# A hybrid encoder trunk on eight cores: copies, squares, V's first tiles and loads in another order, and attention pairs without projections ahead of a head's last transposes

## Chip, cores and metric

One Trainium2 chip, all 8 of its cores. Each core computes one sequence of a batch of 8 and does not talk to the others. The time is device microseconds of the slowest core. TensorE is called PE here, ScalarE ACT, VectorE DVE, GpSimd POOL and SyncE SP.

## The reference, cut to what matters

Two layers, each on x of shape (2048, 1024) per core:

```python
h = rms_norm(x, pre_g)
z = h @ w_in      # q, k, v, g_a | p_in, g_b | s_u, s_v, g_c, each 512 wide
o = diff_attention(q, k, v, lam)      # 4 heads, two maps each, chunk-causal
y_a = rms_norm(o, subln_g) * (1.0 - lam_init)
y_b = multi_scale_pool(p_in, ...)     # trailing means minus the frame, linear map
y_c = spatial_gating(s_u, s_v, ...)   # gelu(u) * (W_s LN(gelu(v)) + b)
ys = stack([y_a, y_b, y_c]) * silu(stack([g_a, g_b, g_c]))
branch = einsum('bsnw,nwd->bsnd', ys, w_branch)
merged = sum(sigmoid(h @ w_merge + b_merge) * branch, axis=n)
x = x + rms_norm(merged @ w_out, post_g)
```

`diff_attention` is (softmax(q1 k1^T) - lam softmax(q2 k2^T)) v, with a mask by chunks of 64 positions.

## The kernel before

It is written by engine: each engine runs its own program in order, and semaphores join them. X stays in SBUF as 16 tiles of 128 rows. A layer goes through these stages.

1. **Normalise, V, gate.** `x_squares(l, t)` on ACT sums the squares of a tile, `x_rstd` on POOL makes its rsqrt (two small operations), `x_scaled` on DVE writes the scaled tile to XS (4 slots), `tr(l, t, b)` on PE makes 8 transposes into bank b, and `tr_out(l, t)` on ACT copies that bank to HT, the transposed activations. `v_tile(t)` on PE is 8 matmuls of V for tile t and needs `tr_out` of its tile; `ga_block` then projects the gate of attention. In layer 0 this stage begins the kernel: X comes by 16 transfers on SP's queue, V's weights by POOL's. In layer 1, tiles 0 to 7 were scaled and transposed in the merge stage of layer 0; x_squares of 8 to 15 are done during the last output projection of layer 0, and tiles 8 to 15 are transposed between V's tiles, all in bank 1, each as soon as the copy before it has emptied the bank.
2. **Attention.** `ITEMS` are 160 (head, query block of 512, key tile of 128, r), r >= 0 on the diagonal. PE issues in pairs: `scores` of items g+2 and g+3, `weighted` of g and g+1, and behind the pair what `BACKGROUND[g]` holds, at most one unit: half of a projection of Q or K (4 matmuls) or a transposition `te_unit` of a finished block; both use bank 7. ACT does one exponential per item. DVE empties the banks, and works through `COMBINE[g]`, the parts 0 to 6 by which a finished block n is divided by its sums, subtracted, squared, summed and scaled to ONB (part 6 needs an rsqrt from POOL). Per head there are blocks of 4, 8, 12 and 16 items; the last item of block 3 is 39, of block 7 79, of block 11 119, of block 15 159. Table entries count items from a block's last one.
3. **Pooling and SGU branches**, with PE at projections nearly throughout.
4. **Merge**, in two halves `hf` of 1024 rows: 8 columns `c` of gates and branches per half, with one weight block C each (C1_1 is the one for half 1, column 1), then 8 output tiles `tl` with two weight blocks. Per output tile ACT squares (`out_squares`), POOL makes the rsqrt (`out_rstd`), DVE scales both halves and adds the upper one to X, and POOL adds the lower one (`add_lower`).

Weights go through a ring of 3 slots. `load()` on POOL issues the next block in a fixed order of blocks, after a wait until PE has finished with the block three before. POOL does this in order with its other work, so a load also waits for what stands ahead of it in POOL's program.

Of the kernel before, what the change touches and what calls it, by code (L numbers as in the profile page):

```python
# [11 lines left out]
L = 2  # L12
T = 2048
D = 1024
NT = 16
# [35 lines left out]
BACKGROUND = [[] for _ in ITEMS]  # L51
_halves = [("QK", h, u, k0) for h, u in LATER_QK for k0 in (0, 4)]
LATE = set(range(0, len(ITEMS), 2))
_turns = [(_g + (13, 11, 9, 9)[_n % 4], ("TE", _n // 4, _n % 4, 0)) for _n, _g in enumerate(BLOCK_END[:-1])]
for _g in range(0, len(ITEMS), 2):
    if _turns and _turns[0][0] <= _g + 1 and (not _halves or _halves[0][3] == 0):
        BACKGROUND[_g].append(_turns.pop(0)[1])
    elif _halves:
        BACKGROUND[_g].append(_halves.pop(0))
# [4 lines left out]
COMBINE = [[] for _ in range(len(ITEMS) + 16)]  # L64
for _n, _g in enumerate(BLOCK_END):
    for _part, _at in enumerate(((4, 4, 5, 6, 9, 9, 11), (3, 3, 4, 5, 6, 7, 9), (1, 1, 2, 3, 4, 5, 7),
                                 (1, 1, 2, 5, 5, 6, 8))[_n % 4]):
        COMBINE[_g + _at].append((_n, _part))
for _parts in COMBINE:
    _parts.sort()  # L70
# [152 lines left out]
def pe_program(nc, M, S, B, last_use):  # L223
# [41 lines left out]
    def tr(l, t, b):  # L265

        PT = PS[:, b, :].bitcast(BF16).rearrange("p (k n) -> p k n", k=8)
        pe.wait_ge(S.xs, 16 * l + t + 1)
        open_bank(("TR", l, t), b)
        for k in range(8):  # L270
            ins = pe.transpose(out=PT[:, k, :], in_=M.XS[:, t % 4, k * 128:(k + 1) * 128], identity=M.IDENT[:])  # L271
        filled(ins, ("TR", l, t))

    pe.wait_ge(S.ident, 16)
    for l in range(L):
# [16 lines left out]
                proj_fm(held["GA"], c * 128, tb, ("GA", l, c, tb), c)  # L292
        if l == 0:

            for t in range(3):
                tr(l, t, 6 + t % 2)
            for t in range(NT):
                v_tile(t)
                if t + 3 < NT:
                    tr(l, t + 3, 6 + (t + 3) % 2)  # L300
            for tb in range(4):
                ga_block(tb)
        else:

            for t in range(NT):
                v_tile(t)
                if 1 <= t <= 8:
                    tr(l, t + 7, 1)
            for tb in range(4):
                ga_block(tb)  # L310
# [165 lines left out]
        for hf in range(2):  # L476
# [37 lines left out]
            for tl in range(8):  # L514
                t = hf * 8 + tl
# [14 lines left out]
def act_program(nc, M, S, B):  # L530
# [32 lines left out]
    def tr_out(l, t):  # L563
        b = wait_full(("TR", l, t))
        PT = PS[:, b, :].bitcast(BF16).rearrange("p (k n) -> p k n", k=8)
        drain(act.copy(out=M.HT[:, :, t * 128:(t + 1) * 128], in_=PT), b)
# [3 lines left out]
    for l in range(L):  # L570
        def ga_block(tb):
            for c in range(4):
                b = wait_full(("GA", l, c, tb))
                drain(act.activation(out=M.YA[:, c, tb * 512:(tb + 1) * 512], in_=PS[:, b, :], func=AF.Silu), b)
        if l == 0:
            for t in range(16):
                x_squares(l, t)
                if t >= 2:
                    tr_out(l, t - 2)
            tr_out(l, 14)  # L580
            tr_out(l, 15)
        else:
            for t in range(8, 16):
                tr_out(l, t)
        for tb in range(4):
            ga_block(tb)

        act.wait_ge(S.lam, 4 if l == 0 else 7)
        act.activation(out=M.ST[:, 4:8], in_=M.ST[:, 0:4], func=AF.Exp).then_inc(S.lam_exp, 1)
        for g, (h, qb, kt, r) in enumerate(ITEMS):  # L590

            c0 = 128 * max(r, 0)
            b = wait_full(("S", l, g))
            drain(act.activation(out=M.PTB[:, g % 4, :, c0:512], in_=PS[:, b - 1:b + 1, c0:512], func=AF.Exp,  # L594
                                 scale=0.125), b)

        act.wait_ge(S.const, 2 * l + 2)

        def pm_out(ui):
            g, hp = POOL_UNITS[ui]  # L600
            for j in range(2):
                p = 2 * ui + j
                b = wait_full(("PM", l, ui, j))
                if p >= 2:
                    act.wait_ge(S.yb, 16 * l + p - 1)
                drain(act.activation(out=M.TMPB[:, j, :], in_=PS[:, b, :], func=AF.Identity, scale=pp(l, 28 + g),  # L606
                                     bias=M.ST[:, 10 + g:11 + g]), b)
        for ui, (g, hp) in enumerate(POOL_UNITS):
            for j in range(2):
                c0 = 16 + 16 * hp + j * 512  # L610
                b = wait_full(("PIN", l, ui, j))
                if ui >= 2:
                    act.wait_ge(S.pl, 8 * l + ui - 1)
                ins = act.copy(out=M.PIN[:, hp, c0:c0 + 512], in_=PS[:, b, :])
                if hp == 0 and j == 1:

                    if ui >= 1:
                        act.wait_ge(S.pl, 8 * l + ui)
                    ins = act.copy(out=M.PIN[:, 1, 16:32], in_=PS[:, b, 496:512])
                drain(ins, b)  # L620
            for j in range(2):
                tb = 2 * hp + j
                b = wait_full(("GB", l, ui, j))
                drain(act.activation(out=M.YB[:, g, tb * 512:(tb + 1) * 512], in_=PS[:, b, :], func=AF.Silu), b)
            if ui > 0:
                pm_out(ui - 1)
        pm_out(7)


        act.wait_ge(S.yb, 16 * (l + 1))  # L630
        for t in range(NT):
            b = wait_full(("SV", l, t))
            drain(act.activation(out=M.GV[:, t, :], in_=PS[:, b, :], func=AF.Gelu), b)

        def gc_su(u):
            if u < 16:
                tb, c = u // 4, u % 4
                b = wait_full(("GC", l, u))
                drain(act.activation(out=M.YC[:, c, tb * 512:(tb + 1) * 512], in_=PS[:, b, :], func=AF.Silu), b)
            else:  # L640
                s = u - 16
                b = wait_full(("SU", l, s))
                if s >= 2:
                    act.wait_ge(S.ycp, 16 * l + s - 1)
                drain(act.activation(out=M.TMPC[:, s % 2, :], in_=PS[:, b, :], func=AF.Gelu), b)

        for u in range(32):
            gc_su(u)


        before = None

        act.wait_ge(S.yc, 16 * (l + 1))
        for hf in range(2):
            if hf == 1:
                act.wait_ge(S.pss, 16 * l + 8)
            for c in range(8):
                if hf == 1 and l + 1 < L:
                    x_squares(l + 1, c)
                for tbl in range(2):  # L660
                    for n in range(3):
                        b = wait_full(("G", l, hf, c, tbl, n))
                        if before is not None:
                            pb, pn = B.at[("BR", l) + before + (n,)]
                            act.wait_ge(S.drained[pb], pn)
                        drain(act.activation(out=M.GT[:, n, :], in_=PS[:, b, :], func=AF.Sigmoid, bias=pp(l, n * 8 + c)), b)  # L666
                    before = (hf, c, tbl)
                if hf == 1 and l + 1 < L:
                    tr_out(l + 1, c)

            for n in range(3):
                pb, pn = B.at[("BR", l) + before + (n,)]
                act.wait_ge(S.drained[pb], pn)
            for tl in range(8):
                t = hf * 8 + tl
                b = wait_full(("WO", l, t, 1))
                if tl > 0:
                    act.wait_ge(S.pss, 16 * l + t)
                if hf == 1 and l + 1 < L and tl >= 3:
                    act.wait_ge(S.ss, 16 * (l + 1) + t - 2)  # L680
                act.activation(out=M.JUNK, in_=PS[:, b - 1:b + 1, :], func=AF.Square,  # L681
                               accum_out=M.PSS[:, t:t + 1]).then_inc(S.pss, 1)
                if hf == 1 and l + 1 < L:
                    if tl >= 2:
                        x_squares(l + 1, t - 2)
            if hf == 1 and l + 1 < L:
                x_squares(l + 1, 14)
                x_squares(l + 1, 15)
    act.wait_ge(S.xp, 16 * L)
    act.dma_start(out=M.y_d[T - 128:T, 0:512], in_=M.X[:, NT - 1, 0:512]).then_inc(S.out, 16)  # L690

# [277 lines left out]
def pool_program(nc, M, S, B, last_use):  # L969
# [42 lines left out]
    def out_rstd(l, t):  # L1012
        pool.wait_ge(S.pss, 16 * l + t + 1)
        rsqrt(M.PR, M.PMS, M.PSS, t, D, (S.pms, 16 * l + t + 1), S.pr)
# [9 lines left out]
    for l in range(L):  # L1024
# [59 lines left out]
        for hf in range(2):  # L1084
# [17 lines left out]
            for tl in range(8):  # L1102
                t = hf * 8 + tl
                if tl > 0:
                    add_lower(l, t - 1)
                out_rstd(l, t)
                if tl == 7:

                    load()
                    load()  # L1110
                if hf == 1 and l + 1 < L and tl >= 2:
                    x_rstd(l + 1, t - 2)
# [117 lines left out]
```

## Time and profile before

| | |
|---|---|
| timed runs, median (lowest to highest of 3) | 1463.32 us (1462.84 to 1463.69) |
| the profiled execution's own time | 1462.14 us |
| its span, core 0 | 1461.0 us |
| spans of cores 0 to 7 | 1461.0, 1457.2, 1456.1, 1460.2, 1455.8, 1460.6, 1460.3, 1457.2 |
| granted clock of PE, mean, cores 0 to 7 | 0.994 to 0.996 |
| PE busy | 1374.7 us (94%) |
| DVE, ACT, POOL busy | 720.0 (49%), 654.1 (45%), 482.5 (33%) |
| chain that ended last, by engine | PE 76%, DVE 8%, issue 7%, POOL 4%, ACT 3%, DMA 2% |

The span runs from the first to the last instruction of core 0, the slowest; the execution's own time is 1.1 us more. The chain is the series of steps that ended last, each followed back to what released it. The profile's lines say which line of the kernel an instruction comes from: L258 is a V tile (and other token-major projections), L271 a transpose of X, L323 a projection of Q or K, L340 a transpose of ONB, L357 scores, L377 weighted sums, L487 gates in the merge, L561 squares of X, L566 the copy to HT, L594 the exponentials, L726 the scaled tile, L780 the copy out of bank 7, L819 ONB, L999 a weight load, L1018 POOL's sum.

### The profile page before, as it was taken

How to read it: one execution, taken by the hardware profiler on the slowest of the kernel's cores; microseconds unless marked ns; L12 is line 12 of the kernel's file. 1: busy time of each engine (PE TensorE's matmuls, PEld its weight loads, DVE VectorE, ACT ScalarE, POOL GpSimd, SP SyncE). 2: the span in 40 equal slices, each digit the busy share in tenths (PEclk: the TensorE clock that was granted, in tenths of full speed). 3: DMA queues.
4: the chain of work that ended last, by engine and by line, in shares of the span. 5: the costliest groups of instructions: out<-in, count | busy, mean ns of one | idle time of the engine just before them, and what ended most of it. 6: DMA issues, size and time to landing. Idle time of an engine off the chain costs nothing.

```text
span 1461.0 us, 25687 instructions; the slowest of 8 cores (1455.8 to 1461.0 us)
## 1 busy us (share of the span) xinstructions
PE 1374.7 (94%) x8586; PEld 682.1 (47%) x8736; DVE 720.0 (49%) x1089; ACT 654.1 (45%) x920; POOL 482.5 (33%) x554
## 2 busy tenths in 40 slices
PE   4999989899999999999979999988999999999997
PEld 2545555544444444444444455554444444444443
DVE  3526666685742225333461466666776322252225
ACT  5547767644332223333442577775543322222222
POOL 2301110145453335443540001111464433453335
PEclk9999999999999999999989999999999999999999
DMA  8500101203234352643330001101033243465442
GB/s 242 122 16 16 30 4 28 52 1 59 37 59 82 65 76 48 112 83 62 59 65 15 16 16 30 30 11 42 6 53 66 40 90 65 70 169 98 90 65 116
DMA packets 23854, 88.05 MB, mean 60 GB/s; under 512 B 2480, under 2 KB 11184, under 8 KB 17840
## 3 DMA queue, kind: packets, MB, share of 16 engines
q0 software_dynamic: 17104, 65.62, 26.6%
q1 hardware_dynamic: 6336, 19.99, 3.9%
q8 instruction: 75, 1.23, 0.3%
q10 hardware_dynamic: 288, 0.79, 0.2%
q14 instruction: 51, 0.42, 0.1%
HBM read 143.62 MB, written 8.39 MB: 104 GB/s over the span
## 4 chain that ended last, share of the span: by engine, by line
PE 76%; DVE 8%; issue 7%; POOL 4%; ACT 3%; DMA 2%; DVEq 0%; POOLq 0%; SPq 0%; ACTq 0%
PE PS L487 22%; PE PS L251 16%; PE PS L505 11%; PE PS L258 7%; PE PS L377 6%; PE PS L323 5%; PE PS L357 3%; PE PS L523 3%; ACT PTB L594 2%; DMA X<-x 1%; POOL X L1018 1%; POOL OR L1051 1%; DVE OT L960 1%; POOL ST L1006 1%; PE PS L271 1%
## 5 line engine op out<-in xcount | busy, mean ns | idle before, releaser
L487 PE MATMUL PS<-HT,RING 128*128 128x512 bf16 x1505 | 339.9, 379 | 3.7 <-DMA RING<-w_c 2.1
L594 ACT ACTIVATE PTB<-PS 128x1024 bf16<-128x1024 f32 (+1 forms) x320 | 267.4, 894 | 110.6 <-PE PS L357 63.3
L942 DVE TENSOR_TENSOR M<-PS,GT 128x512 f32<-128x512 f32 x192 | 132.5, 691 | 326.5 <-PE PS L505 229.0
L251 PE MATMUL PS<-HT,RING 128*128 128x512 bf16 x1251 | 281.1, 379 | 1.5
L666 ACT ACTIVATE GT<-PS,VPP 128x512 bf16<-128x512 f32 x192 | 131.4, 686 | 320.8 <-PE PS L487 320.8
L487 PEld LDWEIGHTS PS<-HT,RING 128*128 128x128 bf16 x1536 | 149.7, 98 | 181.3 <-issue 2.3
L251 PEld LDWEIGHTS PS<-HT,RING 128*128 128x128 bf16 x1280 | 123.8, 98 | 143.0
L1089 POOL TENSOR_TENSOR M<-M 128x512 f32<-128x512 f32 x64 | 80.6, 1260 | 248.0 <-DVE M L942 248.0
L377 PE MATMUL PS<-VA,PTB 128*128 128x130 bf16 x2176 | 152.2, 221 | 0.1
L377 PEld LDWEIGHTS PS<-VA,PTB 128*128 128x128 bf16 x2176 | 123.9, 98 | 41.1 <-issue 38.2
L323 PE MATMUL PS<-HT,RING 128*128 128x512 bf16 x462 | 119.4, 379 | 4.2 <-DVE YA L785 1.3
L1048 POOL TENSOR_SCALAR OR<-OSS 128x4 f32<-128x4 f32 x32 | 6.1, 191 | 347.5 <-DVE OSS L814 347.5
L258 PE MATMUL PS<-RING,HT 128*128 128x512 bf16 x498 | 116.9, 387 | 0.7
L523 PE MATMUL PS<-RING,MG 128*128 128x512 bf16 x502 | 110.3, 379 | 0.7 <-issue 0.2
L357 PE MATMUL PS<-QK 64*128 64x512 bf16 (+3 forms) x640 | 96.1, 350 | 14.4 <-ACT PTB L594 12.6
L1097 POOL TENSOR_TENSOR MG<-M 128x512 bf16<-128x512 f32 x64 | 80.9, 1264 | 65.0 <-DVE M L942 65.0
L780 DVE CAST QK<-PS 128x512 bf16<-128x512 f32 x64 | 44.1, 689 | 70.7 <-PE PS L323 70.6
L523 PEld LDWEIGHTS PS<-RING,MG 128*128 128x128 bf16 x512 | 49.9, 98 | 60.7 <-issue 0.9
L258 PEld LDWEIGHTS PS<-RING,HT 128*128 128x128 bf16 x512 | 50.1, 100 | 57.2 <-issue 3.6
L1061 POOL TENSOR_TENSOR YB<-YB,TMPB 128x512 bf16<-128x512 bf16 x32 | 51.0, 1616 | 61.4 <-ACT TMPB L606 61.4
L357 PEld LDWEIGHTS PS<-QK 64*128 64x128 bf16 x640 | 29.7, 93 | 83.2 <-issue 75.0
L681 ACT ACTIVATE GT<-PS 128x1024 bf16<-128x1024 f32 x32 | 32.7, 1023 | 78.3 <-PE PS L523 78.3
(99 smaller groups left out, 1513.7 us busy)
## 6 DMA issues: line engine op xcount, KB each, us to landing
RING<-w_c POOLq DMA_DIRECT2D x32, 1152.0 KB, 10.0
RING<-w_in_p POOLq DMA_DIRECT2D x14, 1024.0 KB, 9.6
X<-x SPq DMA_DIRECT2D x16, 512.0 KB, 12.8
RING<-w_out_p POOLq DMA_DIRECT2D x8, 1024.0 KB, 11.5
y<-X SPq DMA_DIRECT2D x15, 512.0 KB, 2.6
RING<-w_in_p POOLq DMA_DIRECT2D x8, 512.0 KB, 5.3
POSTG<-post_g_rep SPq DMA_DIRECT2D x2, 512.0 KB, 9.9
PREG<-pre_g_rep ACTq DMA_DIRECT2D x1, 512.0 KB, 6.3
```

The source lines that it names most:

```text
L251: ins = pe.matmul(out=PS[:, b, :], lhsT=W[:, k, col0:col0 + 128], rhs=HT[:, k, tb * 512:(tb + 1) * 512], start=(k == 0), stop=(k == 7))
L258: ins = pe.matmul(out=PS[:, b, :], lhsT=HT[:, k, t * 128:(t + 1) * 128], rhs=W[:, k, :], start=(k == 0), stop=(k == 7))
L323: ins = pe.matmul(out=PS[:, b, :], lhsT=holder[h][:, k, col0:col0 + 128], rhs=HT[:, k, tb * 512:(tb + 1) * 512], start=(k == 0), stop=(k = ...
L357: ins = pe.matmul(out=PS[:, b0 + m, c0:512], lhsT=M.QK[rows, h % 2, 1, kt * 128:(kt + 1) * 128], rhs=M.QK[rows, h % 2, 0, qb * 512 + c0:(q ...
L377: ins = pe.matmul(out=PS[:, b, c:c + 130], lhsT=M.PTB[:, g % 4, m, j * 128:(j + 1) * 128], rhs=M.VA[:, kt, h, 0:130], start=first, stop=(r ...
L487: ins = pe.matmul(out=PS[:, b, :], lhsT=W[:, (n * 8 + k) * 128:(n * 8 + k + 1) * 128], rhs=HT[:, k, tb * 512:(tb + 1) * 512], start=(k == ...
L505: ins = pe.matmul(out=PS[:, b, :], lhsT=W[:, o:o + 128], rhs=Ys[n][:, k, tb * 512:(tb + 1) * 512], start=(k == 0), stop=(k == 3))
L523: ins = pe.matmul(out=PS[:, b, :], lhsT=M.MG[:, k, tl * 128:(tl + 1) * 128], rhs=Wo[hc][:, k, :], start=(k == 0), stop=(k == 7))
L594: drain(act.activation(out=M.PTB[:, g % 4, :, c0:512], in_=PS[:, b - 1:b + 1, c0:512], func=AF.Exp, scale=0.125), b)
L666: drain(act.activation(out=M.GT[:, n, :], in_=PS[:, b, :], func=AF.Sigmoid, bias=pp(l, n * 8 + c)), b)
L942: drain(dve.tensor_tensor(out=(M.M0, M.M1, M.M1)[n][:], in0=PS[:, b, :], in1=M.GT[:, n, :], op=ALU.mult), b)
L1097: pool.tensor_tensor(out=M.MG[:, c, tbl * 512:(tbl + 1) * 512], in0=M.M0[:], in1=M.M1[:], op=ALU.add).then_inc(S.mg, 1)
```

## The change

Six edits. (1) In the table BACKGROUND, the transposes of a head's last block are only placed if the pair before has nothing in the background; so items 50, 88 and 130 get none, the transposes of blocks 3 and 11 go from 50 and 130 to 52 and 132, that of block 7 stays at 90, and half projections behind them move back, the last from 134 to 142; transposes of the blocks in between move where the table fills differently. (2) The combine parts 3, 5 and 6 of a head's last block move from 5, 6 and 8 items after it to 2, 5 and 7. (3) PE's order in layer 0: two transposes instead of three ahead of V's tile 0, tile 1 behind it, then transposes 2 and 3, and one after each further tile. (4) ACT's order there: copies 0 and 1 directly after squares 1 and 2, then copy t-2 after square t from t = 4 on. (5) ACT's squares 14 and 15 for layer 1 stand behind copies 8 and 9 of layer 1 instead of ahead of copy 8. (6) POOL issues the first of the two loads at the last output tile of a half ahead of that tile's rsqrt instead of behind it.

```diff
--- before.py
+++ after.py
@@ -54,6 +54,9 @@
 _turns = [(_g + (13, 11, 9, 9)[_n % 4], ("TE", _n // 4, _n % 4, 0)) for _n, _g in enumerate(BLOCK_END[:-1])]
 for _g in range(0, len(ITEMS), 2):
     if _turns and _turns[0][0] <= _g + 1 and (not _halves or _halves[0][3] == 0):
+
+        if _halves and _turns[0][1][2] == 3 and BACKGROUND[_g - 2]:
+            continue
         BACKGROUND[_g].append(_turns.pop(0)[1])
     elif _halves:
         BACKGROUND[_g].append(_halves.pop(0))
@@ -64,7 +67,7 @@
 COMBINE = [[] for _ in range(len(ITEMS) + 16)]
 for _n, _g in enumerate(BLOCK_END):
     for _part, _at in enumerate(((4, 4, 5, 6, 9, 9, 11), (3, 3, 4, 5, 6, 7, 9), (1, 1, 2, 3, 4, 5, 7),
-                                 (1, 1, 2, 5, 5, 6, 8))[_n % 4]):
+                                 (1, 1, 2, 2, 5, 5, 7))[_n % 4]):
         COMBINE[_g + _at].append((_n, _part))
 for _parts in COMBINE:
     _parts.sort()
@@ -292,12 +295,14 @@
                 proj_fm(held["GA"], c * 128, tb, ("GA", l, c, tb), c)
         if l == 0:
 
-            for t in range(3):
+            for t in range(2):
                 tr(l, t, 6 + t % 2)
             for t in range(NT):
                 v_tile(t)
-                if t + 3 < NT:
-                    tr(l, t + 3, 6 + (t + 3) % 2)
+                if t == 1:
+                    tr(l, 2, 6)
+                if 1 <= t < NT - 2:
+                    tr(l, t + 2, 6 + t % 2)
             for tb in range(4):
                 ga_block(tb)
         else:
@@ -573,15 +578,21 @@
                 b = wait_full(("GA", l, c, tb))
                 drain(act.activation(out=M.YA[:, c, tb * 512:(tb + 1) * 512], in_=PS[:, b, :], func=AF.Silu), b)
         if l == 0:
+
             for t in range(16):
                 x_squares(l, t)
-                if t >= 2:
+                if t in (1, 2):
+                    tr_out(l, t - 1)
+                elif t >= 4:
                     tr_out(l, t - 2)
             tr_out(l, 14)
             tr_out(l, 15)
         else:
+
             for t in range(8, 16):
                 tr_out(l, t)
+                if t < 10:
+                    x_squares(l, t + 6)
         for tb in range(4):
             ga_block(tb)
 
@@ -683,9 +694,6 @@
                 if hf == 1 and l + 1 < L:
                     if tl >= 2:
                         x_squares(l + 1, t - 2)
-            if hf == 1 and l + 1 < L:
-                x_squares(l + 1, 14)
-                x_squares(l + 1, 15)
     act.wait_ge(S.xp, 16 * L)
     act.dma_start(out=M.y_d[T - 128:T, 0:512], in_=M.X[:, NT - 1, 0:512]).then_inc(S.out, 16)
 
@@ -1103,10 +1111,11 @@
                 t = hf * 8 + tl
                 if tl > 0:
                     add_lower(l, t - 1)
+                if tl == 7:
+
+                    load()
                 out_rstd(l, t)
                 if tl == 7:
-
-                    load()
                     load()
                 if hf == 1 and l + 1 < L and tl >= 2:
                     x_rstd(l + 1, t - 2)
```

## Rows read from the trace of the kernel before

**Rows 1.** Waits of core 0: engine, line, awaited; us in total, times, longest

```profile
PE PS L271 <- DVE YB L726: 21.7, 3, 14.4
...
PE PS L340 <- DVE QK L780: 14.1, 18, 1.3
...
PE PS L357 <- ACT PTB L594: 12.6, 32, 1.1
...
PE PS L271 <- ACT HT L566: 7.3, 1, 7.3
...
PE PS L340 <- DVE ONB L819: 4.3, 4, 1.1
...
PE PS L487 <- DMA RING<-w_c: 2.1, 1, 2.1
```

**Rows 2.** Timeline, 0 to 30 us: start, duration, engine, line, instruction [idle before]

```profile
2.35 0.54 POOL L999 DMA_DIRECT2D RING<-w_in_p  x1
...
19.06 1.01 PE L271 MATMUL PS<-IDENT,YB 128*128 128x128 bf16 x8 [3.68 <-DVE YB L726]
19.87 1.06 ACT L561 ACTIVATE GT<-X 128x1024 bf16<-128x1024 f32 x1 [3.39 <-DMA X<-x]
...
24.30 1.28 DVE L726 SCALAR_TENSOR_TENSOR YB<-X,ST,PREG 128x1024 bf16<-128x1024 f32 x1 [0.85 <-POOL ST L1006]
```

**Rows 3.** Chain that ended last, 0 to 60 us: start, duration, step

```profile
24.71 3.03 PE PS L258 x8
27.74 0.45 PE PS L271 x8
28.19 1.73 PE PS L258 x8
```

**Rows 4.** DMA issues, first microseconds: KB each, us to landing

```profile
RING<-w_in_p POOLq DMA_DIRECT2D x1, 1024.0 KB, 16.7
...
X<-x SPq DMA_DIRECT2D x1, 512.0 KB, 6.0
```

**Rows 5.** Timeline at the change of layers, 690 to 760 us

```profile
739.07 0.61 PE L271 MATMUL PS<-IDENT,YB 128*128 128x128 bf16 x8
...
746.48 1.06 ACT L561 ACTIVATE GT<-X 128x1024 bf16<-128x1024 f32 x1 [4.07 <-POOL X L1018]
```

**Rows 6.** Chain that ended last, 690 to 760 us

```profile
748.68 1.01 PE PS L271 x8
749.69 3.41 PE PS L258 x8
753.10 0.85 PE PS L271 x8
```

**Rows 7.** Windows, core 0, then core 3; the third number from the end is PE's clock

```profile
744.00:745.00 1.00, 0.00 (x0) 0.00 (x0) 0.90 (x2) 0.00 (x0) 0.85 (x3) 0.51 0.00 0
...
746.00:747.00 1.00, 0.00 (x0) 0.00 (x0) 1.00 (x1) 0.69 (x1) 0.92 (x2) 0.65 1.18 213
```

**Rows 8.** Timeline of attention in layer 0, 149 to 187 us

```profile
154.61 1.94 ACT L594 ACTIVATE PTB<-PS 128x1024 bf16<-128x1024 f32 x2 [1.30 <-PE PS L357]
...
156.50 0.38 PE L340 MATMUL PS<-IDENT,ONB 128*128 128x128 bf16 x4 [1.32 <-DVE QK L780]
...
159.52 0.61 PE L357 MATMUL PS<-QK 64*128 64x512 bf16 x4
...
160.97 1.03 PE L323 MATMUL PS<-HT,RING 128*128 128x512 bf16 x4
...
161.93 0.60 PE L357 MATMUL PS<-QK 64*128 64x512 bf16 x4
...
185.84 0.28 PE L357 MATMUL PS<-QK 64*128 64x256 bf16 x2
```

**Rows 9.** Timeline of POOL in layer 1's merge, 1265 to 1320 us

```profile
1300.85 0.52 POOL L1003 TENSOR_SCALAR ST<-ST 128x1 f32<-128x1 f32 x1
...
1302.02 1.17 POOL L999 DMA_DIRECT2D RING<-w_c  x2
```

## The prediction

> **What bounds the kernel now.** TensorE (PE) is busy for 94% of the span and leads the chain of work that ended last, so the first view to read is the list of PE's waits, and of those only the ones the change touches [rows 1]. There are five. PE waits 21.7 us in three places for scaled X tiles at the start, of which 14.4 us is the first one and lies before anything can run. It waits 7.3 us once for a copy of ScalarE (ACT). It waits 14.1 us in 18 places, ahead of the attention transposes, for VectorE (DVE) to empty bank 7, 12.6 us in 32 places for ACT's exponentials, and 4.3 us in four places for the normalised block ONB. Elsewhere PE runs matmul after matmul, and an edit there can give nothing.
>
> The second view is the timeline around those waits. At the start the reader is to see transpose 1 end at 20.07 and V's tile 0 follow only at 24.71 in the chain, behind transpose 2 [rows 2, 3], and beside it that V's weights, issued at 2.35, land 16.7 us later, at 19.05 [rows 2, 4]. At the change of layers PE is idle from about 741.4 to 748.68, and the copy it waits for stands behind two squares on ACT, of which the second starts at 746.48 because it needs a sum from GpSimd (POOL) [rows 5, 6]. In attention the reader is to see how long a pair of items is on PE and on ACT [rows 8]. Last, PE waits 2.1 us for one weight block in layer 1 [rows 1, 9].
>
> **The start (order of transposes and V's tiles, order of copies and squares).** No work is added. ACT's copy 0 now follows square 1 and is done well before 19; PE can start V's tile 0 right behind transpose 1, at 20.07, with the weights there since 19.05. Before, it began at 24.71, 4.64 us later: PE idle for 3.63 and transpose 2 for 1.01 [rows 3]. Tile 0 takes as long as it did, 3.0 us, to 23.1; copy 1 follows square 2, which starts at 19.87, and ends about 21.9, in time. Tile 1 ends near 24.9, transpose 2 near 25.3. Transpose 3 waits for the scaled tile that DVE ends at 25.58 (24.30 plus 1.28), and tile 2 waits for copy 2, behind transpose 2 by one copy of 1.0 us: together 0.75 us of new waits. Before, tile 2 had one more transpose (0.45 us) ahead of it. So the gain is 4.64 - 0.75 - 0.45 = 3.4 us. From there one transpose and one V tile take 2.17 us of PE (0.45 and 1.73) [rows 3], a square and a copy take ACT about 1.95, and X tile 5, issued at 19.81, is there after 6.0 us, at 25.8, when square 5 wants it at 26.3 [rows 4]. What hides this is V's weights being there 1.0 us ahead of tile 0; each microsecond by which they land after 20.07 is lost. I take 3.4, with 2.0 to 3.7 as bounds: below, an X tile 0.7 us late at each of two squares; above, PE's idle time of 3.63.
>
> **The change of layers (squares 14 and 15 behind copies 8 and 9).** Transpose 8 ends at 739.68, so copy 8 ends at 740.8 instead of waiting for both squares. PE goes on: tile 2 to 741.25, transpose 9, tile 3, transpose 10, tile 4, to 745.6. ACT does square 14, copy 9, then square 15, which still starts at 746.48, since POOL's sum sets it; copy 10 stands behind that and ends at 748.6. So the stall isn't gone: PE waits 2.8 us for bank 1 ahead of transpose 11, and at 748.6 it has behind it two transposes and two tiles, 2 x (0.45 + 1.73) = 4.4 us, that before were still to come. What else was lost there is the clock: in the eight matmuls after 749.69 each took 0.427 us, twice the 0.216 of full rate, and over transposes 9 and 10 and tile 3 that cost 1.01 + 3.41 + 0.85 less 0.45 + 1.73 + 0.45, 2.64 us [rows 6]. If the clock stays up the stretch gives 4.4 + 2.6 = 7.0; if it falls, 4.4.
>
> Whether it stays is read from the granted clock [rows 7]: on core 0 it was 1.00 until 744.0 and 0.51 in the next microsecond, 2.6 us after PE stopped; on core 3, which stopped within 0.2 us of it, it fell only in 746 to 747, about 5 us after. The new gap of 2.8 us lies between. Two levels, 2.4 and 1.2 GHz, are what the row shows. The four cores that end last lie within 1 us of each other, so one of them meeting the fall is likelier than none. I take a loss of 1.9, hence 5.1 us, with 4.4 and 7.1 as bounds.
>
> The Trainium skill says the same from the other side ("TensorE: Matmul & The Clock Gate", What's actually happening): half rate is the default and activity releases it, by how busy PE has been lately. By that rule a gap that is shorter but still a gap may keep the loss, and the sum would be 18.0 instead of 18.7; by the rows with no fall it would be 20.6.
>
> **The load in front of the last rsqrt of a half.** POOL now issues C1_1 right after a sum, at 1300.85 instead of 1302.02, and rsqrt 7 goes 0.6 us later; DVE's output tile behind it is 0.6 late too, under a PE that has 15 us of C1_0 to run. Four of the eight cores, the four longest, have this wait in layer 1 (2.1 us on core 0). It shrinks by 1.17, to 0.9 [rows 1, 9]. Bounds 0 (the transfer only shares its engines differently) and 2.1. In layer 0 this block lands in time already, and in the second half of layer 0 the loads are for V's successor blocks, needed tens of microseconds later: nothing, though rsqrt 15 is 0.4 us later and the second load no later, so that POOL's sum 15 stays where it is within 0.1.
>
> **Attention.** What matters is a pair of items: full scores, full weighted sums and a half projection take PE 159.52 to 161.93, 2.41 us, of which the half projection is 0.96 (160.97 to 161.93) and the rest 1.45. ACT's exponentials of a pair are 1.94 [rows 8]. So a pair with a projection is bound by PE; one without by ACT, at 1.96. A transposition unit costs PE 0.31.
>
> Per layer three pairs lose their background (at items 50, 88, 130), the transposes of blocks 3, 7 and 11 stand one pair later or have an empty one ahead, and three half projections come later: the last ones fall on items 140 and 142, in the stretch bound by ACT, where PE has slack. The waits of 1.32 us ahead of the three transposes vanish [rows 8], because DVE has emptied bank 7 a pair earlier and because combine parts 3, 5 and 6 come sooner. What comes in their place: PE is now ahead of ACT. After pair 50 the next scores need the banks of exponentials that run 154.61 to 156.55, so weighted sums start at 156.95 instead of 157.35, and a pair later at 158.85 instead of 160.06. I walked all pairs of block stretch 50 to 76: they took from 154.1, where the scores ahead of the exponentials of 154.61 begin, to 185.84, 31.7 us, for 27.6 us of PE's work, and should take 28.6 for 26.6: 3.2 gained, one half projection (0.96) of it only put off. At 88 and 90 likewise 1.8. At 130 to 144 the late projections are worked off: 1.2 gained at first, 0.3 given back, 0.9. The sum is 5.9 per layer if DVE is late nowhere. The lower bound is 1.0: the three waits, 3.96, less three new waits of up to 1.0 for ACT's exponentials. DVE's two operations that move to item 41 (0.69 each) push the emptying of banks 5 and 6 to within 0.2 us of PE's next use, so some waits will come. I take 4.5 per layer, nearer to the walk, 9.0 in all, with 2 and 11.8 as bounds. The loads behind the last projection of a head move two to eight items later, and block SV is needed 70 us after that; the rsqrt of blocks behind them on POOL is not yet due.
>
> **The sum.** 3.4 + 5.1 + 1.2 + 9.0 = 18.7 us. The profiled execution took 1462.14 (span 1461.0); it would take 1443.4. Against the median of the timed runs, 1463.3, 1.2 above it, that is 1444.6.
>
> **The rivals.** *The clock stays up* in the shortened gap on all late cores: 1442.7. For it speaks core 3, against it core 0 [rows 7]. *Attention gives it back*: PE catches up to ACT and waits there instead, only 1.0 per layer is left, 1451.6, and with the smaller bound of the start 1453. For it speaks that ACT already stops PE in 32 places [rows 1]; against it that ACT was idle 1.30 us ahead of the exponentials at 154.61 [rows 8]. *Attention gives the whole walk*: 1441.8. *The start gives nothing*, because V's weights, in competition with X, land 4 us later: 1448.0; the row has 1 us of cover [rows 4]. *Slower than before*: the empty pairs leave PE quiet enough for its clock to fall, at six places. After the gap at 741 the low clock held for the 5.3 us from 748.68 to the end of transpose 10 [rows 6], which cost 2.6; six of these, 15.8, would eat most of the gain. It decides from 6.3 us of work at low clock per place; at 10 us each the time would be 1444.6 + 30 = 1474.6. Against it: waits of 1.32 us inside attention are there already, and the matmuls after them run at full rate [rows 8].
>
> **How the numbers follow.** Forecast 0.42, clock stays 0.18, attention gives back 0.17, whole walk 0.10, start gives nothing 0.08, slower 0.03, and 0.02 that what is gained in each place is absorbed by a wait I don't see, ending within 3 us of before. About 0.2% (3 us) is what a measurement of this kernel tells from no change. The range 1439 to 1452 takes in all but the far end of attention and the slower case. Faster 0.94, within 0.03, slower 0.03.
>
> **What would show it.** Start: V's tile 0 near 20.1, and PE's first long run ending near 56 instead of 59.5. Layers: the 7.27 us wait gone, one near 2.8 us ahead of transpose 11 for a copy of ACT, the granted clock of the next few microseconds. Load: the wait for RING near 0.9 us. Attention: PE's 14.1 us for bank 7 down to some 5, the 12.6 us for exponentials up by 3 to 5. If PE's waits for exponentials grow by 10, or new ones for DVE's copies of O banks appear, the attention step is wrong.

## The result and the profile after

| | before | after | forecast |
|---|---|---|---|
| median of the timed runs, us | 1463.32 | 1446.59 | 1444.6 (1439 to 1452) |
| ratio, 95% interval | | 0.9886 [0.9871, 0.9902] | 0.987 |
| span of the profiled execution, slowest core | 1461.0 | 1444.3 | 1442.3 |
| mean span of its eight cores | 1458.5 | 1442.8 | |

The kernel is 16.7 us faster, 2.0 less than forecast. Executions in which one die ran at a lower clock are left out of every ratio; one experiment below (e5) had too few others for a ratio and is read by its profile.

The page of after, its span and busy times:

```profile
span 1444.3 us, 25837 instructions; the slowest of 8 cores (1441.2 to 1444.3 us)
...
PE 1381.0 (96%) x8736; PEld 682.0 (47%) x8736; DVE 721.5 (50%) x1089; ACT 654.6 (45%) x920; POOL 488.2 (34%) x554
```

The waits of PE on core 0 of after (line awaited; us in total, times, longest), which answer to [rows 1]:

```profile
PE PS L362 <- ACT PTB L605: 21.6, 53, 1.1
PE PS L274 <- DVE YB L734: 17.3, 4, 13.0
PE PS L345 <- DVE QK L788: 3.0, 6, 0.7
PE PS L345 <- DVE ONB L827: 2.3, 2, 1.1
...
PE PS L261 <- DMA RING<-w_in_p: 1.6, 1, 1.6
```

The reader is to see three things. The load's 2.1 us are gone, and ACT's 7.3 us too, but for 2.9 us that stand in the second line under VectorE's name (more on that below). The 14.1 us for bank 7 are 3.0. But the waits for exponentials have grown from 12.6 to 21.6: 9.0 of the 13.1 us that PE no longer waits for bank 7 and ONB are waited for ACT instead.

The change can be followed by stretches that begin and end at named matmuls of PE. In us, mean of the eight cores of the profiled executions:

| stretch | before | after | gained | forecast |
|---|---|---|---|---|
| launch to the first gate projection | 58.5 | 55.9 | 2.65 | 3.4 |
| first Q/K to first PIN projection, layer 0 | 192.1 | 188.6 | 3.54 | 4.5 |
| the same, layer 1 | 192.0 | 188.3 | 3.74 | 4.5 |
| layer 1's V tiles to its gate projection | 40.6 | 35.8 | 4.84 | 5.1 |
| layer 1, C1_0 to C1_1 | 16.6 | 15.7 | 0.84 | 1.2 |
| sum | | | 15.6 | 18.7 |

The mean spans differ by 15.7, so nothing is gained or lost elsewhere. The slowest core gained one more, 16.7. One core of after lost 1.4 us in layer 0's attention: core 2 took 189.8 us there and the others 188.4 to 188.6, because its clock fell at the start of the first head, behind waits of 1.08 and 0.39 us for ACT.

**Start.** PE on core 5 of after, the slowest, then on core 0:

```profile
17.06 1.01 PE L274 MATMUL PS<-IDENT,YB 128*128 128x128 bf16 x8 [1.12 <-DVE YB L734]
19.36 4.92 PE L261 MATMUL PS<-RING,HT 128*128 128x512 bf16 x16 [1.29 <-DMA RING<-w_in_p]
24.12 0.61 PE L274 MATMUL PS<-IDENT,YB 128*128 128x128 bf16 x8
26.17 0.61 PE L274 MATMUL PS<-IDENT,YB 128*128 128x128 bf16 x8 [1.44 <-DVE YB L734]
26.61 1.89 PE L261 MATMUL PS<-RING,HT 128*128 128x512 bf16 x8
```

```profile
17.70 6.47 PE L261 MATMUL PS<-RING,HT 128*128 128x512 bf16 x16 [1.56 <-DMA RING<-w_in_p]
24.00 1.06 PE L274 MATMUL PS<-IDENT,YB 128*128 128x128 bf16 x16
25.86 1.89 PE L261 MATMUL PS<-RING,HT 128*128 128x512 bf16 x8 [0.80 <-ACT HT L571]
```

V's tile 0 now follows transpose 1, as forecast, or V's weights where they are later. Behind the two tiles stand the new waits for a scaled X tile (1.44) or for a copy (0.80).

**Change of layers.** Core 0 of after, then PE and the windows of core 5 (the third number from the end is PE's granted clock):

```profile
738.95 2.47 DVE L734 SCALAR_TENSOR_TENSOR YB<-X,ST,PREG 128x1024 bf16<-128x1024 f32 x2
739.23 1.06 ACT L566 ACTIVATE GT<-X 128x1024 bf16<-128x1024 f32 x1 [3.22 <-DVE X L971]
740.28 0.99 ACT L571 COPY HT<-PS 128x1024 bf16<-128x1024 bf16 x1
...
741.42 0.61 PE L274 MATMUL PS<-IDENT,YB 128*128 128x128 bf16 x8 [2.94 <-DVE YB L734]
741.86 1.89 PE L261 MATMUL PS<-RING,HT 128*128 128x512 bf16 x8
```

```profile
742.42 1.01 PE L274 MATMUL PS<-IDENT,YB 128*128 128x128 bf16 x8 [2.94 <-DVE YB L734]
743.22 3.10 PE L261 MATMUL PS<-RING,HT 128*128 128x512 bf16 x8
746.16 0.61 PE L274 MATMUL PS<-IDENT,YB 128*128 128x128 bf16 x8
```

```profile
743.00:744.00 1.00, 1.00 (x7) 0.52 (x5) 1.00 (x2) 0.48 (x1) 0.99 (x3) 0.50 0.62 70
744.00:745.00 1.00, 1.00 (x4) 0.36 (x3) 1.00 (x3) 0.53 (x1) 0.33 (x1) 0.50 0.86 147
```

The 7.27 us wait [rows 1] is 2.94. The name in brackets is VectorE, but transpose 11 needs scaled tile 11, the first of the two in VectorE's row; one takes 1.28 us [rows 2], so it ends about 740.2, and the second only happens to end at 741.42. What PE waits for is copy 10 on ACT, which ends at 740.28 + 0.99 = 741.27, as was forecast. In e1 below the same wait, 2.89 us, does carry ACT's name. On core 0 the clock stayed at 1.00 and the stretch took 34.3; on the other seven it fell to 0.50, the lower of the two levels, and the stretch took 35.9 to 36.0.

**Attention.** Core 0 of after in layer 0, the place of [rows 8] (times are 3 us earlier), in order of time:

```profile
150.72 0.61 PE L362 MATMUL PS<-QK 64*128 64x512 bf16 x4
151.25 0.51 PE L382 MATMUL PS<-VA,PTB 128*128 128x130 bf16 x6
152.38 0.39 PE L362 MATMUL PS<-QK 64*128 64x512 bf16 x2 [0.61 <-ACT PTB L605]
153.29 0.39 PE L362 MATMUL PS<-QK 64*128 64x512 bf16 x2 [0.52 <-ACT PTB L605]
153.61 1.08 PE L382 MATMUL PS<-VA,PTB 128*128 128x130 bf16 x16
154.53 0.39 PE L345 MATMUL PS<-IDENT,ONB 128*128 128x128 bf16 x4
...
157.32 0.61 PE L362 MATMUL PS<-QK 64*128 64x512 bf16 x4
```

The transposes at 154.53 wait for nothing; before, they waited 1.32. In the empty pair ahead of them PE waits 0.61 + 0.52 = 1.13 for ACT.

### The profile page after: what moved, and what is told of

Read it like the earlier page. It is cut to its first block, busy times and chain, and to the rows that moved or that the text cites. A ratio compares the mean times of both kernels' runs of the same rounds, so it can differ in the third digit from the quotient of the medians.

```text
span 1444.3 us, 25837 instructions; the slowest of 8 cores (1441.2 to 1444.3 us)
## 1 busy us (share of the span) xinstructions
PE 1381.0 (96%) x8736; PEld 682.0 (47%) x8736; DVE 721.5 (50%) x1089; ACT 654.6 (45%) x920; POOL 488.2 (34%) x554
## 4 chain that ended last, share of the span: by engine, by line
PE 80%; issue 6%; DVE 5%; ACT 4%; POOL 3%; DMA 2%; DVEq 0%; SPq 0%; POOLq 0%; ACTq 0%
PE PS L492 22%; PE PS L254 16%; PE PS L510 11%; PE PS L382 7%; PE PS L261 7%; PE PS L328 7%; PE PS L362 4%; ACT PTB L605 3%; PE PS L528 3%; DMA X<-x 1%; DVE OT L968 1%; POOL ST L1014 1%; POOL X L1026 1%; DMA RING<-w_c 1%; PE PS L274 1%
## 5 line engine op out<-in xcount | busy, mean ns | idle before, releaser
L492 PE MATMUL PS<-HT,RING 128*128 128x512 bf16 x1536 | 342.0, 379 | 0.6 <-DMA RING<-w_c 0.6
L254 PE MATMUL PS<-HT,RING 128*128 128x512 bf16 x1280 | 284.1, 379 | 0.0
L328 PE MATMUL PS<-HT,RING 128*128 128x512 bf16 x512 | 129.1, 379 | 0.2
L362 PE MATMUL PS<-QK 64*128 64x512 bf16 (+3 forms) x640 | 97.7, 350 | 22.4 <-ACT PTB L605 21.6
```

Source lines behind the costliest of these rows:

```text
L254: ins = pe.matmul(out=PS[:, b, :], lhsT=W[:, k, col0:col0 + 128], rhs=HT[:, k, tb * 512:(tb + 1) * 512], start=(k == 0), stop=(k == 7))
L328: ins = pe.matmul(out=PS[:, b, :], lhsT=holder[h][:, k, col0:col0 + 128], rhs=HT[:, k, tb * 512:(tb + 1) * 512], start=(k == 0), stop=(k = ...
L362: ins = pe.matmul(out=PS[:, b0 + m, c0:512], lhsT=M.QK[rows, h % 2, 1, kt * 128:(kt + 1) * 128], rhs=M.QK[rows, h % 2, 0, qb * 512 + c0:(q ...
L492: ins = pe.matmul(out=PS[:, b, :], lhsT=W[:, (n * 8 + k) * 128:(n * 8 + k + 1) * 128], rhs=HT[:, k, tb * 512:(tb + 1) * 512], start=(k == ...
```

## The experiments

All are built from the kernel before unless said otherwise. They ran on three chips, four kernels on each, beside runs of the kernel before with medians of 1464.1 (e1 to e4), 1463.7 (e5 to e8) and 1463.7 (e9 to e12). A gain given in us here is the ratio's.

**One part of the change at a time (e1 to e4).**

e1, the change of layers alone:

```
             for t in range(8, 16):
                 tr_out(l, t)
+                if t < 10:
+                    x_squares(l, t + 6)
```

> The kernel before with only the squares 14 and 15 of layer 1 moved behind copies 8 and 9. Theory (PE was held by the copies queued behind two squares, and two transposes and two V tiles now fit in front of the wait that is left): from V's tile 0 of layer 1 to its first gate projection 41.3 us becomes 34.3 on a core whose clock stays up and about 36.0 on a core where it falls in the remaining gap; the whole is 5 to 7 us faster, 1457 to 1458. Rival (the stretch only passes the wait on to DVE's copies out of V's banks or to ACT): the stretch stays above 39 and the whole is less than 2.5 us faster.

Measured: 1459.13, ratio 0.9965 [0.9952, 0.9978], 5.1 us. The stretch took 34.3 on three cores, 35.6 to 37.2 on five, where the clock fell. The stretch is as the theory had it, but for one core at 37.2, and the gain is at the low end of its 5 to 7.

e2, the start alone (order of transposes and V tiles, order of squares and copies):

> The kernel before with only the new order of PE and ACT at the start of layer 0. Theory (V's tile 0 starts behind transpose 1, when V's weights are there): first gate projection 2.5 to 3.7 us earlier on the cores whose second X tile is there by 17 us, the whole 2 to 3.5 us faster. Rival (the arrival of X and of V's weights sets the start, and differs from execution to execution by more than the order does): first gate projection within 1 us of before, the whole within 1 us.

Measured: 1463.12, ratio 0.9995 [0.9985, 1.0005]: 0.7 us, which can't be told from nothing, although the first gate projection starts at 56.7 instead of 58.5 in the mean of cores. Core 3, the slowest, shows at what else the time goes, in layer 1 (PE, then the window):

```profile
1314.32 7.03 PE L489 MATMUL PS<-HT,RING 128*128 128x512 bf16 x24 [2.73 <-DMA RING<-w_c]
```

```profile
1316.00:1317.00 1.00, 1.00 (x4) 0.34 (x3) 0.00 (x0) 0.00 (x0) 0.00 (x0) 0.50 0.99 160
```

It waits 2.73 us for C1_1, and the clock then falls to the lower level: the 24 matmuls behind take 7.03 instead of 5.34, another 1.7. On four other cores of this execution (0, 1, 6 and 7) the clock fell at the start of a layer's attention, behind waits for ACT of at most 1.08 us that stand in the kernel before too, and that layer's attention took 1.2 to 1.4 us longer there. How much of this is chance of one execution is not shown.

e3, attention alone (the empty pairs and the combine table):

```
+        if _halves and _turns[0][1][2] == 3 and BACKGROUND[_g - 2]:
+            continue
...
-                                 (1, 1, 2, 5, 5, 6, 8))[_n % 4]):
+                                 (1, 1, 2, 2, 5, 5, 7))[_n % 4]):
```

> The kernel before with only the two edits of attention, the empty pairs and the earlier combine parts. Theory: 3.7 us less per layer between the first projection of Q and the first of the pooling stage (192.1 to 188.4), 7.4 us faster, 1456. Rival (in the full change part of this stretch's gain came from the other edits, through the clock or the state in which attention is entered): less than 3 us per layer here.

Measured: 1455.79, ratio 0.9945 [0.9929, 0.9962], 8.1 us; 188.6 and 188.3 us a layer instead of 192.1, a gain of 3.5 and 3.8 where the prediction had 4.5 for each.

e4, the load alone:

```
+                if tl == 7:
+                    load()
                 out_rstd(l, t)
                 if tl == 7:
-                    load()
                     load()
```

> The kernel before with only the first of two loads issued ahead of the last rsqrt. Theory: the wait for C1_1 in layer 1 of 1.7 to 2.1 us on four cores becomes 0.5 to 0.9, and nothing else moves; the whole 1.2 us faster at most, 1462.1 to 1463.3. Rival (the block shares the DMA engines with the block behind it and with the output, so an earlier issue lands no earlier): the wait stays within 0.3 us of 2.

Measured: 1461.34, ratio 0.998 [0.9971, 0.999], 2.9 us, against 1.2 forecast. On core 0 PE waits 0.84 us for C1_1, where it waited 2.09 and 0.9 was forecast. The longest stretch from C1_0 to C1_1 is 16.5 us; it was 17.8 before and is up to 18.9 in the other runs with the late load. No core falls to the lower clock behind it. The mean span over cores and runs changes by only 1.2 (1459.3 to 1458.1): what the load takes away is on the slowest cores.

The four gains, 5.1, 0.7, 8.1 and 2.9, add up to 16.8, against 16.7 for the whole change.

**Attention taken apart (e5, e6, e7).**

e5, only the row of the combine table in the diff of e3:

> The kernel before with only combine parts 3, 5 and 6 of a head's last block earlier. Theory (DVE's wait of 1.68 us for POOL's rsqrt, which stood in front of the copy out of bank 7, is now filled by that copy): the three waits of 1.32 us ahead of the transposes of blocks 3, 7 and 11 shrink to below 0.3, but PE then meets ACT's exponentials, which end 0.1 us before the old end of the wait, so that only 0.1 to 0.4 us per place is gained, about 1 us per layer, 2 in all. Rival (the wait of 1.32 was the whole cost): 4.0 us per layer.

Measured: the lowest time is 1455.3 and the longest span 1454.2 (1461.0 before); attention takes 188.9 us a layer. That is 3.2 of the 3.7 of e3. The expectation had 1 us a layer.

e6, only the condition on the empty pairs in the diff of e3:

> The kernel before with only the empty pairs ahead of the transposes of a head's last block. Theory (a half projection, 0.96 us of PE, is put off to a stretch that ACT bounds, three times per layer): 2.5 to 3.5 us per layer between the first projection of Q and the pooling stage, most of the 3.7. Rival (the combine parts do it, the empty pair only gives them time): under 1.5 per layer.

Measured: 1460.57, ratio 0.9979 [0.9969, 0.999]; attention takes 190.2 us in layer 0 and 191.5 in layer 1, a gain of 1.9 and 0.5. Waits of PE on core 0:

```profile
PE PS L359 <- ACT PTB L596: 22.6, 56, 1.1
...
PE PS L379 <- DVE OS L794: 1.9, 6, 0.5
PE PS L342 <- DVE QK L782: 1.8, 4, 0.7
```

The wait for bank 7 is gone with the empty pairs alone, 14.1 us to 1.8, as it is with the combine table alone (1.8 on core 0 of e5). But the wait for exponentials comes as soon as there is an empty pair, and a new one appears, for VectorE's copies out of the output banks.

That layer 1 gains less than layer 0 is the clock's doing. In layer 1 of this execution it fell once on each of the eight cores: on six just behind an empty pair, on two at the start of the first head. Core 0, PE and a window (granted clock 0.50):

```profile
917.17 0.39 PE L359 MATMUL PS<-QK 64*128 64x512 bf16 x2 [0.52 <-ACT PTB L596]
...
918.37 1.58 PE L379 MATMUL PS<-VA,PTB 128*128 128x130 bf16 x13 [0.53 <-DVE OS L794]
919.73 1.91 PE L325 MATMUL PS<-HT,RING 128*128 128x512 bf16 x4
```

```profile
919.00:920.00 1.00, 1.00 (x10) 0.89 (x9) 0.90 (x3) 0.00 (x0) 0.00 (x0) 0.50 0.00 0
```

Four matmuls of a half projection take 1.91 us here and 1.03 at full rate [rows 8]. In layer 0, where no clock fell, the empty pairs alone gain 1.9 us.

e7, the combine table, and the empty pair behind the transposes instead of ahead of them:

```
+    elif _halves and BACKGROUND[_g - 2] and BACKGROUND[_g - 2][0][0] == "TE" and BACKGROUND[_g - 2][0][2] == 3:
+        continue
```

> The kernel before with the combine parts earlier and the empty pair behind the transposes of a head's last block instead of ahead of them; all half projections stand on the same items as in the change. Theory (what counts is how many half projections are put off to items 140 and 142): within 0.6 us per layer of the 3.7 that the change gains. Rival (the empty pair has to stand ahead, for bank 7 to be emptied and ONB to be ready): at least 1.5 us per layer less than the change.

Measured: 1457.43, ratio 0.9954 [0.9938, 0.997]; 188.6 and 188.5 us a layer on most cores. On three cores the clock fell behind an empty pair, after waits of 0.61, 0.52 and 0.35 us, and that layer took 1.2 to 1.6 us more. Apart from these the side of the transposes on which the empty pair lies makes 0.1 to 0.3, so the theory holds.

**Which part of the combine step (e9, e10).** In these two expectations part 3 is called the reduction. That is wrong: part 3 is the sum of the two halves (the 0.68 us TENSOR_TENSOR into OUN), the reduction is part 5, and part 6 makes ONB. What each kernel does is as stated.

```
e9:   (1, 1, 2, 5, 5, 6, 8)  ->  (1, 1, 2, 2, 5, 6, 8)
e10:  (1, 1, 2, 5, 5, 6, 8)  ->  (1, 1, 2, 5, 5, 5, 7)
```

> The kernel before, with one entry of the combine table changed: of a head's last block only part 3 (the reduction, VectorE) comes at item 2 instead of 5; parts 5 and 6 stay at 6 and 8. Theory A (VectorE is late because it sits 1.68 us waiting for GpSimd's reciprocal root ahead of its copy out of bank 7, and the earlier reduction is what ends that wait): each layer's attention takes 188.9 to 189.5 us instead of 192.1, nearly all that the whole edit gave (3.2 a layer), the time is 5 to 6.4 us under before, VectorE's wait for GpSimd there is under 0.3 us and PE's wait for Q/K banks falls from 14.1 to 2 to 4 us. Rival B (what counts is that parts 5 and 6 free output banks and OB sooner): 191.5 to 192.1 a layer and under 1.5 us in the time.

Measured: 1463.58, ratio 0.9997 [0.9987, 1.0007], 192.1 and 192.2 a layer: nothing.

> The kernel before, with parts 5 and 6 of a head's last block one item earlier (5 and 7), part 3 where it was (5). Theory A (as above): VectorE still waits for GpSimd, now ahead of the multiply of part 5 in the same item as the reduction, so the wait stays at 1.5 us or more and grows if anything; attention stays at 191.5 to 193 us a layer and the time within 1.5 us of before, or slower. Rival B: 189 to 190 us a layer and 4 us or more in the time.

Measured: 1456.92, ratio 0.9955 [0.994, 0.997], 188.9 us a layer: all that e5 gave. So the moved sum is worth nothing, and parts 5 and 6 carry the gain of the combine table. VectorE on core 0 of before, then of e10:

```profile
149.78 0.69 DVE L780 CAST QK<-PS 128x512 bf16<-128x512 f32 x1 [1.28 <-PE PS L323]
150.39 0.67 DVE L814 TENSOR_REDUCE OSS<-T 128x4 f32<-128x512 f32 x1
152.74 0.69 DVE L819 TENSOR_TENSOR ONB<-OUN,OR 128x512 bf16<-128x512 f32 x1 [1.68 <-POOL OR L1051]
...
155.67 0.68 DVE L780 CAST QK<-PS 128x512 bf16<-128x512 f32 x1
```

```profile
148.97 0.69 DVE L814 TENSOR_REDUCE OSS<-T 128x4 f32<-128x512 f32 x1
150.15 0.69 DVE L780 CAST QK<-PS 128x512 bf16<-128x512 f32 x1 [0.49 <-PE PS L323]
151.34 0.69 DVE L819 TENSOR_TENSOR ONB<-OUN,OR 128x512 bf16<-128x512 f32 x1 [0.50 <-POOL OR L1051]
...
154.66 0.69 DVE L780 CAST QK<-PS 128x512 bf16<-128x512 f32 x1 [0.32 <-PE PS L323]
```

Before, the reduction stood behind a copy out of bank 7 for which VectorE waited 1.28 us, GpSimd's rsqrt began only then, and VectorE stood 1.68 us for it. With the reduction ahead of that copy, the rsqrt runs beside the wait and the copy, VectorE stands 0.50, and ONB is ready 1.4 us sooner. The queue then has room: the next copy out of bank 7 waits for PE (0.32), where before PE waited for it (1.32). In the pair behind these transposes PE meets ACT (0.27 and 0.52 us, in e5 as in e10), and its weighted sums come only 0.2 us earlier than before; but the waits of 0.41 and 0.73 us at the next two transposes fall to 0 and 0.29 as well. In e5, counted from layer 0's first Q/K matmul on core 0, the transposes of block 3 come 1.2 us earlier than before, those of block 7 2.0, and those of block 11 3.0. Whether the reduction or ONB carries this was not separated.

**The change of layers with square 15 behind copy 10 (e8).** The changed kernel, with

```
-                if t < 10:
-                    x_squares(l, t + 6)
+                if t in (8, 10):
+                    x_squares(l, 14 + (t == 10))
```

> The changed kernel with square 15 of layer 1 behind copy 10 instead of copy 9. Theory (PE's wait of 2.8 us ahead of transpose 11 is one of ACT's order: copy 10 stands behind a square that waits for POOL's sum): the wait moves to transpose 12 and shrinks to about 0.8 us, the granted clock stays up on all cores, and the stretch from V's tile 0 to the first gate projection takes about 32.3 us on every core instead of 34.3 or 36.0; 2 to 3.5 us faster than the change, 1443 to 1444.5. Rival (DVE's scaled tiles, which come one by one behind the output tiles, are late next): the stretch stays at 34 or above.

Measured: 1445.31, ratio 0.9871 [0.9854, 0.9889], the lowest of all, though its interval overlaps that of the changed kernel. Core 0:

```profile
738.94 2.47 DVE L734 SCALAR_TENSOR_TENSOR YB<-X,ST,PREG 128x1024 bf16<-128x1024 f32 x2
...
740.47 0.61 PE L274 MATMUL PS<-IDENT,YB 128*128 128x128 bf16 x8 [1.99 <-DVE YB L734]
740.91 1.89 PE L261 MATMUL PS<-RING,HT 128*128 128x512 bf16 x8
```

The gap is 1.99 instead of 2.94, and the copy no longer ends it: VectorE's scaled tile 11 does (from 738.94 to about 740.2), since VectorE was at the last output tile till then. This is the rival's mechanism, at a smaller price than it named: the theory had 0.8 us left, ahead of transpose 12, and 32.3 for the stretch, the rival 34 or above. The clock fell on two of eight cores; the stretch took 33.4, and 35.1 on those two.

**Whether the start's gain is real (e11, e12).** e11 has the start and the load; e12 is the changed kernel with the start's two edits undone.

> The kernel before with the start's two edits (V's first tiles and copies) and the load moved. The start alone gave 1 us of 1464, the load alone 2.8. Theory A (the start's gain of 2.3 us was eaten in layer 1 by the wait for the out-projection weights that the late load causes, since every core then runs into it): together they give 4.5 to 5.5 us, more than the sum of the two alone (3.8 or less), at 1458.5 to 1459.5 against 1463.7. Rival B (the start's gain is used up elsewhere, for instance by the slowest core getting its input late): together no more than 3.8.

Measured: 1460.81, ratio 0.9979 [0.9969, 0.999], 3.1 us, where the load alone gave 2.9. The theory that the load's wait had eaten the start's gain falls for this pair. The mean span over cores and runs does fall by both: by 2.6 us, where the load alone took 1.2 off it and the start alone 1.4. On three cores PE is now early for other loads, on core 0 for the out-projection's:

```profile
PE PS L525 <- DMA RING<-w_out_p: 1.4, 2, 1.0
```

> The changed kernel with the start's two edits undone; the rest is as changed. Theory A (the start is worth what the stretch to the first gate projection shows, 2.3 us in the mean of cores): 1448.5 to 1449.5, against 1446.5 for the whole change. Rival B (the start is worth 3.4 as forecast): 1450. Rival C (the start is worth nothing in the end, as its run alone suggests): 1446 to 1447.

Measured: 1448.96, ratio 0.99 [0.9884, 0.9916]. By the ratios that is 2.0 us over the whole change, by the medians 2.4. The two intervals overlap, but the lowest time of e12, 1448.68, is 1.6 us above 1447.04, the highest of the four times behind the changed kernel's ratio. Its first gate projection starts 2.6 us later in the mean of cores, and its stretch at the change of layers is 0.7 shorter, since the clock fell there on four cores and not on seven. So with the rest of the change in place the start counts; why it didn't in e11 stays open beyond the waits just shown.

## Why the prediction was right or wrong

**Right in sign and mechanism for the start, the change of layers and the load.** At the start tile 0 began 4.7 us earlier in the mean of cores (23.4 to 18.7), where 4.64 was forecast from [rows 3]. The step that fell short is the 0.75 us of new waits, which are 1.6: between the starts of tile 0 and tile 2 1.2 us more pass than before, and another 0.4 up to the gate projection. With the 0.45 for the transpose, 4.7 - 1.2 - 0.4 - 0.45 = 2.65. The trace names the two causes: X tiles that are late, so that a scaled tile is (1.44 on core 5), and the copy behind a square (0.80). V's weights ended the wait ahead of tile 0 on cores 0 and 5: the cover of 1.0 us [rows 4] is that of one execution of one core.

**Change of layers: 5.1 forecast, 4.8 in the stretch and 5.1 alone.** The new gap was to be 2.8 and is 2.94 (2.89 in e1); the prediction's own times, PE done at 745.6 and the copy at 748.6, give 3.0. That one late core would meet the fall of the clock was right, and it was seven. The rule cited there (the Trainium skill, "TensorE: Matmul & The Clock Gate", What's actually happening), by which a shorter gap may keep the loss, agrees with the granted clock of these seven and not with core 0. That copy 10 behind square 15 ends the gap was right. What the prediction did not give is what stands behind it: VectorE's scaled tile 11, about 1 us earlier, which ends the gap in e8.

**Load: 1.2 forecast, 0.8 in the mean stretch, 2.9 in the time of e4.** On core 0 of e4 the wait is 0.84, where 0.9 was forecast. But the term was sized by core 0's 2.1 us in one execution [rows 1]. The time is that of the slowest core, which changes from run to run and is often one with a long wait, up to 3.15 in e10, and the clock may fall behind it (1.7). The prediction did not count such a fall in this term.

**Attention: the step that was wrong.** 9.0 was forecast and 7.2 measured. The walk took the three waits of 1.32 us to vanish through the empty pairs, since VectorE would have emptied bank 7 a pair earlier, and named the combine parts as a help. Either alone removes these waits, but at different prices: the parts alone gain 3.2 us a layer; the empty pairs alone gain 1.9 with the clock up, and on top of the parts only 0.4 to 0.6. What they save is mostly put off. Of the 1.2 us by which PE comes earlier at an empty pair (before, 5.40 us lay between the scores at 154.12 and those at 159.52, and a full pair more is 2.41; now 6.60 us lie between 150.72 and 157.32) 0.96 is the half projection put off, to be done later. PE then waits for ACT: 9.0 us more over both layers, where 3 to 5 were forecast and 10 was named as the sign of a wrong step. New waits for the output banks, the other sign, are absent after but there with the empty pairs alone (1.9, e6). What the walk did not follow was VectorE's own queue across the block: its 1.68 us for GpSimd were not in the argument, though with them gone the copy out of bank 7 is in time. One of its sums is off as well, 31.7 less 28.6 being 3.1 and not 3.2; that changes nothing.

**The rivals.** "The clock stays up" held on core 0 alone. "Attention gives it back" was right about the mechanism, PE meeting ACT, and wrong about the size, 1.0 a layer: the earlier parts 5 and 6 removed waits that this rival did not count. "The start gives nothing" is what e2 and e11 show when the start stands without the rest, but not in the whole change. "Slower than before", by a clock that falls at the empty pairs, is not seen at them in the changed kernel, nor in e3, e8 and e12. But the mechanism is real: behind an empty pair the clock fell on six cores of e6 and three of e7, though no single wait there is over 0.61 us. Each fall cost 1.2 to 1.6 us where this rival took 2.6.

## What to carry to other kernels

When PE waits for VectorE, read VectorE's queue backwards to the first wait that is its own: here a reduction that feeds a small operation on another engine stood behind a copy that had to wait anyway, and moving it and its successor up was worth some 6.4 of attention's 7.2 us. Work taken out of a stretch bound by one engine and put off to a later one gains only if the later one has slack: count it where it lands. A wait of 2 us or more of PE may cost its length and the clock behind it, and so may a few short waits close together: count both, and read the granted clock behind them. And the time is that of the slowest of eight cores, so a wait that differs between cores is to be sized by its longest, not by one core's row.

## What the runs showed of the hardware

- **The same gap, and the clock falls or doesn't.** After gaps of 2.89 to 2.95 us at the change of layers (e1, after, e12) it fell to the lower level on 16 of 24 cores; after 1.99 us (e8) on two of eight. At the wait for C1_1, 19 gaps of 2.01 to 3.15 us were followed by 24 matmuls that took 1.5 to 1.7 us longer in nine cases (7.03 instead of 5.34) and at full rate in ten; none of the shorter gaps there was. Of all these the shortest gap with a fall was 1.99, the longest without one 2.95. A single gap is not all that counts, for in attention the clock fell after shorter waits: nine times in the fourteen profiled executions behind 1.08 and 0.39 us at the start of the first head, and nine times behind an empty pair (e6, e7), where no wait was over 0.61 us. A case without a fall at C1_1, core 0 of e6:

```profile
1312.96 5.34 PE L489 MATMUL PS<-HT,RING 128*128 128x512 bf16 x24 [2.56 <-DMA RING<-w_c]
```

- **Slow first matmuls under a granted clock of 1.00.** On core 0 of after 16 matmuls of V's first tiles took 6.47 us, 0.40 each, against 0.216 at full rate, while the column of the granted clock stood at 1.00; on core 5 they took 4.92. Tile 0 of before took 3.1 to 3.6 us for eight, depending on the core. At the start that column does not tell the rate.
- **Loads land at different times.** V's first weights, issued at 2.35, let PE begin tile 0 at 17.70 on core 0 of after and at 19.36 on core 5, 15.3 and 17.0 us later. The wait for C1_1 went from none to 3.15 us between the cores of one execution (e10).
